# A hybrid decoder layer on eight cores: residual stream with features on partitions, heads in pairs, plan order kept

## What was changed

- The residual stream lies with features on partitions, in parts of 128 features by 512 tokens. The host turns x and the output. A norm squares the eight parts on ScalarE, adds them with seven additions on GpSimd, sums over partitions by four fp32 products with a column of ones, spreads the inverse root by four fp32 products with an identity, copies that to SBUF on ScalarE, and multiplies eight parts on VectorE; the scaled copies, the bf16 transposes and the scaled evictions go.
- The second feed-forward product and the output projection have the weights as the stationary operand and give one part of 128 features each, with its own eviction; stores go out two parts at a time.
- Feed-forward products rotate through PSUM banks 0 to 2, all other products share banks 3 to 5.
- Scores and attention logits go in pairs of heads: two products of 64 rows each, one on the upper and one on the lower half of the array's rows, back to back into two banks. The mask is multiplied on 1,024 columns at a time, and E has two buffers of 1,024 columns for three of 512; queries have five ring slots for six.
- Feed-forward weights have four slots of 512 KB for five. Mixing weights come in pieces of 384 to 512 KB through four slots, and a gate's slot is loaded again behind its own products.
- The bisection's steps on ScalarE end there (count, sign, new midpoint); before, VectorE made each new midpoint.
- The tables of sine and cosine are made after the first feed-forward products instead of ahead of everything, only chunk 0 of x is loaded at the start, and GpSimd's rotation of q is split into three steps of the plan.
- The costs that the scheduler assumes are changed with the steps; the rank of its threads is not.

```diff
-FW_SLOTS = 5
-MIX_COLS = [1600, 4096, 4096, 4096] + [3072] * 8 + [4096, 4096]
...
+MW_SLOTS = 4
+RING = (3, 4, 5)
+Q_RING = 5
+DOWN = [(0, 4), (4, 8), (8, 12), (12, 16), (16, 20), (20, 22)]
...
+MIX_COLS = [1600] + [2048] * 6 + [1536] * 16 + [2048] * 4
 MIX_AT = [sum(MIX_COLS[:i]) for i in range(len(MIX_COLS) + 1)]
...
-            yield need, ("fs", fb), [("act", 5.2), ("dve", 0.2), ("pool", 1.0)], None
...
-                yield ([("ft", i - 1)] if i else []) + [("fs", fb)], ("fh", i), [("act", 1.1)], None
...
-                yield need, ("ft", i), [("pe", 0.5), ("dve", 1.1)], ((4, 5), 1)
...
+                yield need, ("fs", fb, j), [("act", 0.62)] + ([("pool", 1.3)] if j else []), None
+            yield [("fs", fb, 7)], ("fr", fb), [("pe", 1.0), ("dve", 0.3), ("pool", 1.1)], ((1, RING), 1)
+            yield [("fr", fb)], ("fb", fb), [("pe", 1.5), ("act", 0.62)], ((1, RING), 1)
...
+                yield need, ("ft", fb, half), [("dve", 2.9)], None
...
+        yield [("u3", 4, 1)], ("tab",), [("dve", 16.0), ("act", 3.0)], None
...
-                yield first, ("ga", m), [("pe", 8 * MM), ("act", 0.62)], ((4, 5), 1)
-                yield [], ("pa", m), [("pe", 4 * MM), ("dve", 0.7)], ((4, 5), 1)
-                yield [], ("gp", m), [("pe", 8 * MM), ("act", 0.62)], ((4, 5), 1)
-                yield [], ("pp", m), [("pe", 4 * MM), ("dve", 0.7), ("pool", 1.3)], ((4, 5), 1)
-                yield from next_mix(4 + d, c)
-            for dh in range(2):
-                for tl in range(4):
...
+                yield first, ("ga", m), [("pe", 8 * MM), ("act", 0.62)], ((1, RING), 1)
+                yield [], ("pa", m), [("pe", 4 * MM), ("dve", 0.72)], ((1, RING), 1)
+                yield from next_mix(7 + 2 * d, c)
+                yield [("lm", LOAD_AT[8 + 2 * d, c])], ("gp", m), [("pe", 8 * MM), ("act", 0.62)], ((1, RING), 1)
+                yield [], ("pp", m), [("pe", 4 * MM), ("dve", 0.72), ("pool", 1.4)], ((1, RING), 1)
+                yield from next_mix(8 + 2 * d, c)
+            for dj in range(8):
+                yield [("lm", LOAD_AT[23 + dj // 2, c]), ("pp", 8 * c + 7), ("xb", c)], ("wo", c, dj), [("pe", 8 * MM), ("dve", 0.72)], ((1, RING), 1)
...
+                    yield from next_mix(23 + dj // 2, c)
...
-    x_d = din("x", [S_LEN, D])
+    x_d = din("x", [128, 4, 4096])
...
+    out_d = nc.dram_tensor("out", [128, 4, 4096], F32, kind="ExternalOutput").ap()
+    x1_d = nc.dram_tensor("x1", [128, 4, 4096], F32, kind="Internal").ap()
...
-        mslot = [keep("mw%d" % i, 4096, BF16) for i in range(2)]
+        mslot = [keep("mw%d" % i, 2048, BF16) for i in range(MW_SLOTS)]
...
-        Eb = keep("E", 1536, BF16)
+        Eb = keep("E", 2048, BF16)
...
-                if kind == "ft":
...
+                if kind == "fr":
...
-                    for c in range(8):
-                        tr = e.transpose(out=bank_bf(b)[:, c * 128:(c + 1) * 128], in_=hnf[:, c * 128:(c + 1) * 128], identity=ident)
...
+                        mm = e.matmul(bank(b)[:, tl:tl + 1], lhsT=nacc[:, tl * 128:(tl + 1) * 128], rhs=onesf, start=True, stop=True)
...
+                elif kind == "fb":
...
+                        mm = e.matmul(bank(b)[:, tl * 128:(tl + 1) * 128], lhsT=rstd[:, col:col + 1].to_broadcast([128, 128]), rhs=identf, start=True, stop=True)
...
                 elif kind == "u1":
...
+                    b = (52 * fb + 2 * f) % 3
...
-                        mm = e.matmul(bank(tl), lhsT=gT[:, f, tl * 128:(tl + 1) * 128], rhs=fslot[i % FW_SLOTS][:, f % 4 * 512:f % 4 * 512 + 512], start=f == 0, stop=f == 21)
...
+                        mm = e.matmul(bank(b), lhsT=fslot[i % FW_SLOTS][:, q % 16 * 128:q % 16 * 128 + 128], rhs=gT[:, f, :], start=f == 0, stop=f == 21)
...
                 elif kind == "sc":
...
                         e.wait_ge(a_qiT, t + 1)
                         e.wait_ge(a_kT, 2 * (t // 4) + 2)
-                    take(b)
-                    rows = slice(h % 2 * 64, h % 2 * 64 + 64)
-                    e.matmul(bank(b, n), lhsT=qiTr[rows, t % 6, h // 2, :], rhs=kiT2[rows, s0:s0 + n], start=True, stop=True).then_inc(p_s, 1)
-                    busy[b] = (a_s, no + 1)
+                    take(b0)
+                    take(b1)
+                    e.matmul(bank(b0, n), lhsT=qiTr[0:64, t % Q_RING, j, :], rhs=kiT2[0:64, s0:s0 + n], start=True, stop=True)
+                    e.matmul(bank(b1, n), lhsT=qiTr[64:128, t % Q_RING, j, :], rhs=kiT2[64:128, s0:s0 + n], start=True, stop=True).then_inc(p_s, 1)
+                    busy[b0] = (a_s, 2 * no + 1)
+                    busy[b1] = (a_s, 2 * no + 2)
...
                 elif kind == "qk":
...
-                    take(b)
-                    rows = slice(hp * 64, hp * 64 + 64)
-                    e.matmul(bank(b), lhsT=kT2[rows, jj * 128:(jj + 1) * 128], rhs=qTr[rows, t % 6, :, :], start=True, stop=True).then_inc(p_qk, 1)
-                    busy[b] = (a_e, no + 1)
+                    take(b0)
+                    take(b1)
+                    e.matmul(bank(b0), lhsT=kT2[0:64, jj * 128:(jj + 1) * 128], rhs=qTr[0:64, t % Q_RING, :, :], start=True, stop=True)
+                    e.matmul(bank(b1), lhsT=kT2[64:128, jj * 128:(jj + 1) * 128], rhs=qTr[64:128, t % Q_RING, :, :], start=True, stop=True).then_inc(p_qk, 1)
+                    busy[b0] = busy[b1] = (a_e, no + 1)
                 elif kind == "pv":
...
                     if jj == 0:
-                        take(6 + hp)
-                    e.matmul(bank(6 + hp), lhsT=vaug[:, jj, hp * 64:hp * 64 + 128], rhs=E[no % 3], start=jj == 0, stop=jj == t).then_inc(p_pv, 1)
-                    busy[6 + hp] = (v_ya, t + 1)
+                        take(6)
+                    for hp in range(2):
+                        mm = e.matmul(bank(6 + hp), lhsT=vaug[:, jj, hp * 64:hp * 64 + 128], rhs=E[no % 2][:, hp * 512:hp * 512 + 512], start=jj == 0, stop=jj == t)
...
-                        mm = e.matmul(bank(b), lhsT=mg[:, c, tl * 128:(tl + 1) * 128], rhs=mix_full(j)[:, c, :], start=c == 0, stop=c == 7)
...
+                if kind == "tab":
+                    e.wait_ge(v_tab, 1)
+                    e.activation(out=sinT, in_=sinT, func=AF.Sin).then_inc(a_tab, 1)
+                    e.activation(out=cosT, in_=cosT, func=AF.Sin).then_inc(a_tab, 1)
...
-                    e.activation(out=hnf, in_=x_tile(k, t), func=AF.Copy, scale=rstd[:, 32 * k + t:32 * k + t + 1]).then_inc(a_fh, 1)
...
+                    e.activation(out=nsq[j % 2] if j else nacc, in_=x_part(k, c, j), func=AF.Square).then_inc(a_fsq, 1)
...
+                    e.activation(out=nrb, in_=bank(b), func=AF.Copy).then_inc(a_frb, 1)
...
                     e.wait_ge(p_s, no + 1)
-                    if no >= 2:
-                        e.wait_ge(v_s, no - 1)
-                    e.activation(out=Rr[no % 2][:, 0:n], in_=bank(b, n), func=AF.Relu, scale=wabs[:, t, h:h + 1]).then_inc(a_s, 1)
+                    for hp, b in ((0, b0), (1, b1)):
+                        if no >= 1:
+                            e.wait_ge(v_s, 2 * no - 1 + hp)
+                        e.activation(out=Rr[hp][:, 0:n], in_=bank(b, n), func=AF.Relu, scale=wabs[:, t, 2 * j + hp:2 * j + hp + 1]).then_inc(a_s, 1)
...
-                    e.activation(out=maskb[:, 0:span], in_=sc[t % 2][:, 0:span], func=AF.Sign, scale=-1.0, bias=mid, accum_out=cnt).then_inc(a_cnt, 1)
...
+                    e.activation(out=maskb[:, 0:span], in_=sc[t % 2][:, 0:span], func=AF.Sign, scale=-1.0, bias=mid, accum_out=cnta).then_inc(a_cnt, 1)
+                    e.wait_ge(a_cnt, 2 * acts(t, it) + 1)
+                    e.activation(out=side, in_=cnta, func=AF.Sign, scale=-1.0, bias=half_at[:, t - 2:t - 1]).then_inc(a_cnt, 1)
+                    e.wait_ge(a_cnt, 2 * acts(t, it) + 2)
+                    e.activation(out=mid, in_=side, func=AF.Identity, scale=steps[:, it + 1:it + 2], bias=mid).then_inc(a_mid, 1)
...
-                        e.wait_ge(p_pv, no - 2)
-                    e.activation(out=E[no % 3], in_=bank(b), func=AF.Exp, scale=0.125).then_inc(a_e, 1)
+                    if no >= 2:
+                        e.wait_ge(p_pv, no - 1)
+                    e.activation(out=E[no % 2][:, 0:512], in_=bank(b0), func=AF.Exp, scale=0.125)
+                    e.activation(out=E[no % 2][:, 512:1024], in_=bank(b1), func=AF.Exp, scale=0.125).then_inc(a_e, 1)
...
-                    e.tensor_tensor(out=hT[:, :, i % 4 * 128:i % 4 * 128 + 128], in0=bank_bf(b).rearrange("p (c t) -> p c t", c=8),
-                                    in1=gcol[:, 2 * k, :].unsqueeze(2).to_broadcast([128, 8, 128]), op=ALU.mult).then_inc(v_fh, 1)
...
+                    for j in range(4 * half, 4 * half + 4):
+                        e.scalar_tensor_tensor(out=hT[:, j, :], in0=x_part(k, ch, j), scalar=gcol[:, 2 * k, j:j + 1], in1=nrb, op0=ALU.mult, op1=ALU.mult).then_inc(v_fh, 1)
...
```

(90 more changed lines are left out.)

772 lines of the change are left out of this document (415 added, 357 removed).

## What the kernel has to compute

```python
def swiglu(h, w1, w3, w2):                       # D_FF = 2816
    return (silu(h @ w1) * (h @ w3)) @ w2

x = x + 0.5 * swiglu(rms_norm(x, ffn1_norm), ffn1_w1, ffn1_w3, ffn1_w2)
h = rms_norm(x, mix_norm)
q, k, v, qi, ki, wi, u, g_attn, g_pool = split(h @ w_in)   # 8 q heads of 64, one k and one v head,
                                                           # 8 indexer heads of 64, u of 512, gates of 1024
q, k = rope(rms_norm(q)), rope(rms_norm(k)); qi, ki = rope(qi), rope(ki)
# per query t: score[s] = sum_h wi[t,h] * relu(qi[t,h] . ki[s]), causal; keep the 256 best keys
# softmax attention of the 8 q heads over the kept keys
y_attn = dsa_attention(q, k, v, qi, ki, wi, topk)
y_pool = multiscale_pool(u, pool_w, pool_b, pool_scale)    # windows 2, 4, 8, 16
merged = sigmoid(g_attn) * (y_attn @ proj_attn) + sigmoid(g_pool) * (y_pool @ proj_pool)
x = x + merged @ w_out
x = x + 0.5 * swiglu(rms_norm(x, ffn2_norm), ffn2_w1, ffn2_w3, ffn2_w2)
```

## Where the time went without the edit

| | before |
|---|---|
| time, median of 3 runs | 1905.87 us (1902.66 to 1908.13) |
| profiled execution, its own time | 1909.12 us |
| span of its slowest core (3) | 1907.6 us |
| spans of the 8 cores | 1892.1 to 1907.6 us |
| TensorE busy with matmuls | 1664.2 us (87%), 7,320 matmuls |
| VectorE busy | 1177.3 us (62%) |
| ScalarE busy | 886.1 us (46%) |
| GpSimd busy | 410.2 us (22%) |
| granted TensorE clock, share of full speed (core 3) | 0.928 |
| DMA moved by the core | 221.73 MB, mean 116 GB/s |

### One profiled run, no edit

The page is one execution under the profiler, slowest core; times in us unless marked ns, Lnnn a source line. Parts: engine busy times, 40 slices in busy tenths (PEclk is TensorE's granted clock), DMA queues, the critical chain, the costliest instruction groups (busy, mean ns, idle before and its releaser), DMA issues.

```text
span 1907.6 us, 26533 instructions; the slowest of 8 cores (1892.1 to 1907.6 us)
## 1 busy us (share of the span) xinstructions
PE 1664.2 (87%) x7320; PEld 665.6 (35%) x7320; DVE 1177.3 (62%) x2182; ACT 886.1 (46%) x1464; POOL 410.2 (22%) x569
## 2 busy tenths in 40 slices
PE   3999887899996799999998998998867999977798
PEld 1444333343432333334333343333222333223343
DVE  4434585578555588877667779775566886522341
ACT  3113453435344575564556665565465767411210
POOL 1111443124322134201221014402121010011110
PEclk9999998999998799999999999999775999878899
DMA  9999775776785466677745693647520665734495
GB/s 190 150 141 177 138 117 93 146 154 105 133 139 120 89 113 116 109 157 139 131 86 98 105 161 63 114 81 156 120 39 17 100 101 91 163 66 78 77 154 124
DMA packets 57022, 221.73 MB, mean 116 GB/s; under 512 B 6448, under 2 KB 6704, under 8 KB 54320
## 3 DMA queue, kind: packets, MB, share of 16 engines
q0 software_dynamic: 47376, 186.34, 60.2%
q1 hardware_dynamic: 9504, 33.70, 5.1%
HBM read 389.55 MB, written 16.78 MB: 213 GB/s over the span
## 4 chain that ended last, share of the span: by engine, by line
PE 63%; DVE 16%; issue 9%; ACT 5%; DMA 3%; POOL 2%; DVEq 1%; ACTq 0%; POOLq 0%; SPq 0%
PE pp L460 13%; PE pp L486 13%; PE pp L473 11%; PE pp L611 5%; DMA mw<-mix_w 3%; PE pp L641 3%; PE pp L572 3%; PE pp L600 3%; PE pp L592 3%; PE pp L629 2%; DVE rcp L1073 2%; PE pp L527 2%; PE pp L553 2%; DVE maskb L1041 2%; ACT maskb L766 2%
## 5 line engine op out<-in xcount | busy, mean ns | idle before, releaser
L460 PE MATMUL pp<-hT,fw 128*128 128x512 bf16 x1408 | 362.6, 392 | 22.6 <-DVE th L874 14.0
L486 PE MATMUL pp<-fw,gT 128*128 128x512 bf16 x1408 | 340.3, 387 | 11.7 <-DVE xs L886 6.1
L473 PE MATMUL pp<-hT,fw 128*128 128x512 bf16 x1408 | 350.1, 385 | 0.0
L759 ACT ACTIVATE R<-pp,wabs 128x512 f32<-128x512 f32 (+3 forms) x320 | 195.0, 620 | 140.9 <-PE pp L572 128.8
L681 ACT ACTIVATE th<-pp 128x512 f32<-128x512 f32 x176 | 105.0, 597 | 278.1 <-PE pp L460 275.9
L1008 DVE SCALAR_TENSOR_TENSOR sc<-R,wsgn,sc 128x512 f32<-128x512 f32 (+3 forms) x280 | 199.9, 726 | 51.0 <-ACT R L759 48.1
L766 ACT ACTIVATE maskb<-sc,sm 128x384 bf16<-128x384 f32 (+13 forms) x154 | 201.0, 1305 | 63.8 <-DVE sm L1047 60.2
L1126 POOL DMA_DIRECT2D fw<-ffn_up x176 | 95.4, 543 | 478.2 <-PE pp L473 375.9
L460 PEld LDWEIGHTS pp<-hT,fw 128*128 128x128 bf16 x1408 | 129.7, 100 | 191.9 <-issue 65.9
L486 PEld LDWEIGHTS pp<-fw,gT 128*128 128x128 bf16 x1408 | 131.5, 99 | 181.0 <-issue 48.2
L473 PEld LDWEIGHTS pp<-hT,fw 128*128 128x128 bf16 x1408 | 131.0, 99 | 164.2 <-issue 28.1
(11 more groups left out here) (154 smaller groups left out, 1702.0 us busy)
## 6 DMA issues: line engine op xcount, KB each, us to landing
fw<-ffn_up POOLq DMA_DIRECT2D x176, 512.0 KB, 7.7
fw<-ffn_down POOLq DMA_DIRECT2D x80, 512.0 KB, 6.6
mw<-mix_w POOLq DMA_DIRECT2D x32, 768.0 KB, 7.7
mw<-mix_w POOLq DMA_DIRECT2D x20, 1024.0 KB, 9.3
xs<-x SPq DMA_DIRECT2D x32, 512.0 KB, 10.4
x<-xs SPq DMA_DIRECT2D x16, 512.0 KB, 12.4
out<-xs SPq DMA_DIRECT2D x16, 512.0 KB, 8.5
fw<-ffn_down POOLq DMA_DIRECT2D x16, 256.0 KB, 3.9
```

Of the source, the lines that this page charges most:

```text
L460: mm = e.matmul(bank(n % 2), lhsT=wv[:, c, :], rhs=hT[:, c, :], start=c == 0, stop=c == 7)
L473: mm = e.matmul(bank(2 + n % 2), lhsT=wv[:, c, :], rhs=hT[:, c, :], start=c == 0, stop=c == 7)
L486: mm = e.matmul(bank(tl), lhsT=gT[:, f, tl * 128:(tl + 1) * 128], rhs=fslot[i % FW_SLOTS][:, f % 4 * 512:f % 4 * 512 + 512], start=f == 0, ...
L759: e.activation(out=Rr[no % 2][:, 0:n], in_=bank(b, n), func=AF.Relu, scale=wabs[:, t, h:h + 1]).then_inc(a_s, 1)
```

## A guess before measuring

TensorE was taken to bound the kernel, busy for 1664 of 1908 us. Gains of 50 us (pairs), 25 us (merge) and 8 us (start) sum to 83 us, so 1906 - 83 = 1823 us, range 1772 to 1882 us.

## On the chip

New time over old: 1.0365, so slower.

The changed kernel takes 1979.11 us in the median (before: 1907.0 us in the runs beside it); the ratio is 1.0365 with a 95% interval of 1.030 to 1.043. It is slower, and 1979 lies outside the range of 1772 to 1882 us.

The account below looks back on a forecast made before the run.

Parts of the forecast that it names:

- The step that failed: Whole kernel: with TensorE as the bound, savings in attention, merge and start were summed, 50 + 25 + 8 = 83 us.
- two thirds: Scores and logits: the share counted of 74 us of TensorE time saved by side-by-side products, 50 us.
- The pairs: Scores and logits: two 64-row products cost one stream, saving 74 us of TensorE time, of which 50 us count.
- The merge: Merge of the last chunk: four half-size slots, released earlier, hide 25 us of 30.3 us of waits for mixing weights.
- The start: First transposes wait 26.8 us; a shorter load and later tables give back about 8 us after the new norm chain.
- The way to be slower that was named: Whole kernel: no overlap, evictions exposed by three banks, norm additions delaying weight loads; 1928 us, chance of slower 0.10.

## Looking back

### Why the prediction was wrong

- **The main cause: pairs of heads met an order of ranks that had been right for single heads.** The kernel came out 3.65% slower (interval 3.0 to 4.3%), where it was to become 83 us faster. Ranking the merge of the older chunk behind scores and attention, one line of the scheduler and nothing else, brought it to 1.24% slower (1.03 to 1.45%); the median core fell from 1958.9 to 1911.0 us, 48 of the 61.6 us lost. A single-bank product of the merge can start when one bank of three is free, a pair needs two, and attention stands last among the mixing threads. So in the changed kernel the first logits of tile 12, the first 128 queries of the last chunk, ran 86 us after TensorE began to transpose their mask, where it had been 3 us. Each mask waits for the attention of the tile before, so the lag is handed on: the last mask came 87 us late, while the feed-forward block meant to cover it ended only 34 us late. From the end of that block to the last attention product 79.0 us passed instead of 27.8, with TensorE busy for half of them and at a granted clock of 0.53 (0.59 before). The same line in the kernel before makes it slower, 1897.3 to 1968.9 us, so the rank alone is no fault: the meeting of the two is.
- **It is the need for two banks that starves the attention, as far as the plan goes.** The function that makes the plan, make_plan, can be run by itself from the source, without a chip. It puts the first logits of tile 12 88 us behind their mask in the changed kernel. With one bank written in place of two as the need of a pair of logits, and nothing else changed, it puts them 6 us behind it, and the last attention product 30 us earlier; with one bank for the pairs of scores too, it is 7 us and 11 us earlier. These are planned times; no run has either plan.
- **The step that failed: the sum priced work and took the order of the steps and all other waits as given.** It said "TensorE bounds this kernel", counted two thirds of the TensorE time that the pairs save, and had no term for the plan, although the plan is made anew from the new costs and bank needs. TensorE did lose work, 84 us on core 3 (1664.2 to 1580.1), but its idle time there rose from 243 to 377 us. The rank of the merge, priced at nothing, was worth the 48 us above.
- **The pairs were sized about right.** Two 64-row products start at most 0.01 us apart. Scores and logits keep TensorE busy for 122.4 us on core 3 where it was 215.0, so 93 us less; 74 were predicted. With both products of each pair forced onto one half of the array (the odd heads then read the even heads' operands) TensorE worked 61 us more and the kernel took 1.7% longer, some 33 us. So a little over half of the saved time counts in this kernel; two thirds, 50 us, were predicted. The Trainium skill, page "TensorEngine Tiling (Array Packing)", section "PSUM Bottleneck", says that tiling speeds TensorE up but not the eviction from PSUM. The trace agrees: 102.9 us of idle stand before the pairs of logits, 65.8 of them behind ScalarE's evictions of scores; before the change it was 14.7 and 9.8 us.
- **The merge gained, but its waits had been read too large.** From the last attention product to the last output projection 69.2 us pass instead of 87.0: 17.8 us gained, 25 predicted. The prediction added up four transfers of mixing weights, 30.3 us; TensorE stood idle for such weights for only 16.9 us in that stretch, 11.3 before the merge's gate products and 5.6 before the output projection. The granted clock in the stretch was also higher, 0.93 instead of 0.86.
- **The start had the wrong sign.** The first product came 3.8 us earlier (8 predicted), but block 0, the first feed-forward pass, took 145.6 us instead of 120.1. Two causes lie side by side: the sine and cosine tables on VectorE stop TensorE for 10.15 us, and with the tables in front it waits the same 10.15 us for a feed-forward weight that takes 19.72 us behind the moved loads of x and mixing weights. Tables alone put back gained nothing. With the loads put back as well, block 0 took 127.8 us, and the kernel, its merge still ranked last, took 0.9997 (0.9959 to 1.0036) of the time before.
- **The way to be slower that was named came true in one part.** It named pairs that don't overlap, three banks that expose evictions, and a norm chain that holds back weight loads. The pairs overlap. The evictions are exposed: besides the waits before the pairs, TensorE waits 53.0 us for VectorE's evictions before the second of the two first feed-forward products, where such waits came to 14.0 us before. The norm chain costs 5 us in block 0 (one wait of 4.96 us for an activation that stood behind squares waiting for GpSimd); over the whole it was not measured by itself.
- **Open.** With the merge ranked last and the start put back, TensorE works 100 us less than before on core 3 (1564.0 us), and the kernel still gains nothing. Its idle time is 340 us instead of 243, with 53 us of waits before the logits and 44 before the scores for ScalarE's evictions (12 and 21 before), and 45 instead of 14 for VectorE's evictions of the first feed-forward products. How much of this is due to three banks for the feed-forward products, to three banks shared by the pairs, and to the norm chain wasn't separated. With single heads again, in three banks and with the old rank, the kernel is 2.6% slower than before (1.9 to 3.3%), with attention at most 11 us behind its mask; on the four cores whose clock didn't fall in block 0 (last section) it is 21.5 us, and block 0 alone ends 21.0 us later there.

### What to carry to other kernels

When a plan is made by priorities, a change that makes one step need more of a shared resource also changes who wins it: look, tile by tile, at the lag between an input's readiness and its first use, before and after, and try the ranks again together with the change. The scheduler can be asked before any run: by its own costs, which are not those of the chip, it put the end of TensorE's work at 1730 us for the kernel before, at 1750 for the changed one and at 1720 for the changed one with the merge ranked last. A busy share of the whole doesn't say whether saved work counts; the stretch where the filler work ends and the chain lies open decides. Nor is the length of a transfer in the chain the time that an engine loses by it. If a wait disappears and another of the same length takes its place, two causes ran side by side, and neither may be judged by removing it alone.

### What was not expected of the hardware

On core 7 the granted clock stood at 0.81 from 110 to 200 us, with TensorE busy all the time, while core 3 had 0.98 in the same stretch of the same execution; the core got 343 matmuls done instead of 387 and ended 22 us later. Columns: length, busy PE, PEld, DVE, ACT, POOL, clock, DMA share, GB/s; core 7 first, then core 3.

```profile
110.00:200.00 90.00, 88.78 (x343) 37.46 (x342) 23.71 (x35) 11.49 (x19) 19.57 (x27) 0.81 0.79 136
110.00:200.00 90.00, 83.83 (x387) 37.95 (x386) 32.23 (x49) 12.73 (x22) 22.24 (x31) 0.98 0.93 155
```

Core 6 had 0.81 there too, cores 4 and 5 of the same die 0.97 and 0.99. The Trainium skill, page "TensorE: Matmul & The Clock Gate", section "Seeing it yourself", tells of a peak-current limit that takes a whole die to 13/16 of the clock under dense matmuls on three cores. The level agrees (13/16 is 0.81), the reach does not: here two of four cores had it, and in the kernel before none had it in this stretch (0.98 to 1.00), with all eight busy for 82 to 84 of the 90 us. Each of the profiled executions of the changed kernel and its variants had one or two such pairs of neighbouring cores (0 and 1, 2 and 3, 4 and 5 or 6 and 7) at 0.80 or 0.81 in this stretch, and the kernel before had none with either rank of the merge. The cause stays open. It bears on the result: the slowest core lost 72 us by the change, from 1907.6 to 1979.6, and the median core 61.6.
